# Expert pieces of two chunks by 1024 columns, worked in three groups of two PSUM banks

## The diff under test

A piece becomes two chunks by 1024 columns, so every row of it is a run of 4 KB. A piece is still 1 MB, a pair still has 24 pieces, and there are still 12 places. A pair is now worked in three groups: columns 0 to 1023 of w1, columns 1024 to 2047 of w1, and w2. A group takes four steps of two chunks each; in a step TensorE runs each chunk against the left 512 columns into bank 0 and the right 512 into bank 1, so both banks are open through the whole group, and both are read at its end. TensorE waits for `lins` before it writes the biases of the second group and before the first product of w2, and for `y_taken` before the first biases of the next pair.

`put_back` of a pair moves into the next pair: half of it stands between the first and the second group, the other half one step later, and after the last pair both halves stand behind the loop. It no longer adds up in banks 4 to 7 but writes each pair of 256-column blocks into bank 2 or 3 (`summed`), and VectorE adds it from there to the residual, times gate2, eight operations of 128 x 256 in a pair (`add_put`). The b2 sums are added to the residual once, ahead of pair 0. The stage on VectorE behind the experts goes. The b2 matmuls in `mixture` are split in two columns blocks each.

The diff, cut to its core:

```diff
@@ moe_piece, moe_load
-        return at.rearrange("p a b -> p (a b)").rearrange("p (k c) -> p k c", k=4)
+        return at.rearrange("p a b -> p (a b)").rearrange("p (k c) -> p k c", k=2)
...
-        o, h = j // 4, j // 2 % 2
-        name, c = ("w_mlp1", o) if o < 4 else ("w_mlp2", o - 4)
+        g, kk = j // 8, j // 2 % 4
+        name, c = ("w_mlp1", g) if g < 2 else ("w_mlp2", 0)
         w = self.dram[name][0].rearrange("e (c p) n -> e p c n", p=P)
-        src = w[bass.ds(expert, 1), :, 4 * h:4 * h + 4, 512 * c:512 * c + 512]
+        src = w[bass.ds(expert, 1), :, 2 * kk:2 * kk + 2, 1024 * c:1024 * c + 1024]
@@ mixture, TensorE
-        out = [self.bank[o % 2] for o in range(6)]
+        out = self.bank[0:2]
+        summed = lambda d: self.bank[2 + d // 2 % 2][:, S * (d % 2):S * (d % 2) + S]
...
+                def products_of(i, tiles, g, kk, lhs):
+
+                    for m in range(2):
+                        j = 8 * g + 2 * kk + m
+                        pe.wait_ge(landed[j % slots], i * (16 * chunks // slots) + 16 * (j // slots + 1))
+                    for k in (2 * kk, 2 * kk + 1):
+                        for o in range(2):
                             for c, n_cols, m in tiles:
                                 mm = nc.tensor.matmul(out[o][c:c + n_cols, :], lhs[:, k, c:c + n_cols],
-                                                      self.moe_piece(4 * o + 2 * h + m)[:, k % 4, :],
-                                                      start=(o >= 4 and k == 0), stop=(k == KC - 1),
+                                                      self.moe_piece(8 * g + 2 * kk + m)[:, k % 2, 512 * o:512 * o + 512],
+                                                      start=(g == 2 and k == 0), stop=(k == KC - 1),
                                                       skip_group_check=True)
...
+                def put_back(d0):
+
+                    for d in (d0, d0 + 1):
+                        mm = nc.tensor.matmul(summed(d), y[:, P * d:P * d + P], back[:, :], start=(d == d0),
+                                              stop=(d > d0), skip_group_check=True)
+                    mm.then_inc(put_ready.sem, 1)
...
+                def put_second(i):
+
+                    for half in range(2):
+                        pe.wait_ge(put_added.sem, i * 4 + (half + 1))
+                        put_back(4 + 2 * half)
...
+                    taken(i, 0)
+                    if after:
+                        pe.wait_ge(y_taken.sem, i * 2)
+                    biases(0)
+                    products_of(i, tiles, 0, 0, x)
+                    yield
+                    for kk in (1, 2, 3):
+                        products_of(i, tiles, 0, kk, x)
+                        yield
+                    if after:
+                        put_first(i)
+                    pe.wait_ge(lins.sem, i * 4 + 2)
+                    biases(1)
+                    products_of(i, tiles, 1, 0, x)
+                    yield
+                    if after:
+                        put_second(i)
+                    products_of(i, tiles, 1, 1, x)
+                    yield
+                    for half in range(2):
+                        pe.wait_ge(put_added.sem, i * 4 + (3 + half))
+                        turn_hidden(i, half)
+                    products_of(i, tiles, 1, 2, x)
+                    yield
+                    products_of(i, tiles, 1, 3, x)
+                    yield
                     pe.wait_ge(sel_ready.sem, i + 2)
+                    for g in range(2):
+                        taken(i, 1 + g)
+                        gather(g)
+                    pe.wait_ge(lins.sem, i * 4 + 4)
+                    products_of(i, tiles, 2, 0, hid)
...
@@ mixture, ScalarE, end of a pair
+                    act.wait_ge(halves_done.sem, i * 12 + (slots // 2 + 12))
+                    for c in range(2):
+                        nc.scalar.copy(y[:, 512 * c:512 * c + 512], out[c][:, :]).then_inc(y_taken.sem, 1)
@@ mixture, VectorE
+                def gate(i, g):
+
+                    dve.wait_ge(halves_done.sem, i * 12 + (slots // 2 + 4 * g + 4))
+                    for o in range(2):
...
+                def add(source, d):
+
+                    r = self.res[:, d, 0:S]
+                    return nc.vector.scalar_tensor_tensor(r, source, self.mod[:, 5, d, 0:1], r, ALU.mult, ALU.add)
...
+                    gate(i, 0)
+                    select_gated(i, tiles)
+                    select(i + 1, tiles_next)
+                    if after:
+                        add_put(i, 0)
+                        add_put(i, 2)
+                    multiply(i, 0)
+                    yield
+                    if after:
+                        add_put(i, 4)
+                        add_put(i, 6)
...
@@ behind the loops
-        with self.stage() as block:
-            @block.vector
-            def _(dve):
-                for d in range(KC):
-                    nc.vector.scalar_tensor_tensor(self.res[:, d, 0:S], acc(d), self.mod[:, 5, d, 0:1],
-                                                   self.res[:, d, 0:S], ALU.mult, ALU.add)
```

More of the change, by code:

```diff
@@ L1914, in turn_hidden, with biases @@
                                                  act_out[:, q % 2, P * j:P * j + P], ident)
                     mm.then_inc(turned.sem, 1)
[L1917 to L1925, removed]
+                def biases(g):
+                    for o in range(2):
+                        nc.tensor.matmul(out[o][:, :], row_of[:, 2 * g + o, :], b1, start=True, stop=False,
+                                         skip_group_check=True)
@@ L1938, in put_back @@
[L1938 to L1942, removed]
+                    mm.then_inc(halves_done.sem, 1)
+                def put_back(d0):
[3 more added lines that the diff above has]
+                    mm.then_inc(put_ready.sem, 1)
@@ L1947, in _ @@
                         pe.wait_ge(turned_taken.sem, g - 1)
-                    gather(g, 1 - g % 2)
+                    gather(g)
                 for d in range(4, KC):
[L1950 to L1955, removed]
-                    pe.wait_ge(rows_ready.sem, i + 1)
[L1958 to L1966, removed]
-                    pe.wait_ge(sel_ready.sem, i + 2)
[L1968 to L1971, removed]
+                    for t in range(2):
+                        mm = nc.tensor.matmul(acc(d)[:, P * t:P * t + P], b2[:, P * d:P * d + P], comb_t[:, P * t:P * t + P],
+                                              start=(d % 2 == 0 and t == 0), stop=(d % 2 == 1 and t == 1),
+                                              skip_group_check=True)
+                        if t == 1:
+                            mm.then_inc(put_ready.sem, 1)
+                        elif d < slots // 2:
+                            mm.then_inc(halves_done.sem, 1)
@@ L1988, in _ @@
                 with pe.Fori(last_uneven + 1, n) as i:
-                    pair(i, even)
+                    for _ in pair(i, even):
+                        pass
+                taken(n, 0)
+                pe.wait_ge(y_taken.sem, n * 2)
+                put_first(n)
+                put_second(n)
             @block.scalar
@@ L2005, in _ @@
                 for g in range(4):
                     act.wait_ge(turned.sem, g + 1)
-                    take(x[:, 2 * g:2 * g + 2, :], 1 - g % 2)
+                    take(x[:, 2 * g:2 * g + 2, :], g % 2)
                 with act.Fori(0, n) as i:
[L2009 to L2023, removed]
+                    for _ in pair(i):
+                        pass
@@ new lines, in gate @@
+                def gate(i, g):
+                    dve.wait_ge(halves_done.sem, i * 12 + (slots // 2 + 4 * g + 4))
+                    for o in range(2):
+                        u = out[o][:, :].rearrange("p (c two) -> p two c", two=2)
+                        nc.vector.tensor_scalar(glu[:, o, :], u[:, 0, :], SWIGLU_LIMIT, None, ALU.min).then_inc(glus.sem, 1)
+                        nc.vector.tensor_scalar(lin[:, o, :], u[:, 1, :], SWIGLU_LIMIT + 1, 1 - SWIGLU_LIMIT, ALU.min, ALU.max)\
+                            .then_inc(lins.sem, 1)
@@ new lines, in multiply @@
+                def multiply(i, g):
+                    for o in range(2):
+                        dve.wait_ge(lins.sem, i * 4 + (2 * g + o + 1))
+                        nc.vector.tensor_tensor(lin[:, o, :], lin[:, o, :], glu[:, o, :], ALU.mult).then_inc(mults.sem, 1)
+                    for o in range(2):
+                        dve.wait_ge(mults.sem, i * 4 + (2 * g + o + 1))
+                        dve.wait_ge(sigs.sem, i * 4 + (2 * g + o + 1))
+                        nc.vector.tensor_tensor(act_out[:, o, :], lin[:, o, :], sig[:, o, :], ALU.mult).then_inc(hidden.sem, 1)
@@ L2080, in _ @@
                 with dve.Fori(FIXED // 2, last_uneven) as i:
[L2081 to L2082 removed]
+                    for _ in pair(i, uneven, uneven):
+                        pass
+                for _ in pair(last_uneven, uneven, even):
```

(5 more changed lines are left out.)

129 lines of the change are left out of this document (87 added, 42 removed).

## The computation

```python
logits = (xt @ router_w + router_b).astype(jnp.float32)      # xt: 256 x 1024
top_vals, top_idx = lax.top_k(logits, TOP_K)                 # TOP_K = 4 of 32 experts
top_w = jax.nn.softmax(top_vals, axis=-1)
...
def expert_step(acc, params):
    w1, b1, w2, b2, gate_e = params                          # w1: 1024 x 2048, w2: 1024 x 1024
    u = xt @ w1 + b1
    glu = jnp.minimum(u[:, ::2], SWIGLU_LIMIT)
    lin = jnp.clip(u[:, 1::2], -SWIGLU_LIMIT, SWIGLU_LIMIT)
    a = glu * jax.nn.sigmoid(SWIGLU_ALPHA * glu) * (lin + 1)
    out = a @ w2 + b2
    return acc + gate_e[:, None] * out.astype(jnp.float32), None
...
return x + gate2 * moe_ffn(h2, router_w, router_b, w_mlp1, b_mlp1, w_mlp2, b_mlp2)
```

## Baseline

| | us |
|---|---|
| median of three runs | 2675.03 |
| lowest, highest | 2674.42, 2677.81 |
| span of the profiled execution, first to last instruction | 2670.3 |
| TensorE busy in it (88%) | 2352.0 |
| VectorE busy (34%) | 914.4 |
| ScalarE busy (27%) | 720.6 |
| GpSimd busy (5%) | 136.0 |

### Profiler output for the unedited kernel

One profiled execution on the slowest core, in us unless ns is written; L12 is line 12 of the kernel. 1 busy time (PEld: TensorE's weight loads), 2 busy tenths in 40 slices (PEclk: granted clock), 3 DMA queues, 4 the chain that ended last, 5 costly groups with the idle time before them and its releaser, 6 DMA issues. The chain is left out here.

```text
span 2670.3 us, 37010 instructions
## 1 busy us (share of the span) xinstructions
PE 2352.0 (88%) x14976; PEld 1562.1 (58%) x14976; DVE 914.4 (34%) x1651; ACT 720.6 (27%) x1166; POOL 136.0 (5%) x145
## 2 busy tenths in 40 slices
PE   6988898888888888888899877989999989888997
PEld 4966533333333333333388655668777788557997
DVE  2355311111111111111131566554334441656665
ACT  3354211111111111111142444342121242445333
POOL 0100000000000000000000213100000100111000
PEclk9989799999999999999999988999999989889999
DMA  9645899999999999999933333322331324434472
GB/s 288 168 159 182 289 386 386 387 387 387 387 387 387 387 387 387 387 387 387 384 93 118 131 127 99 107 79 75 103 99 60 107 64 133 135 103 127 150 196 81
DMA packets 449638, 605.52 MB, mean 227 GB/s; under 512 B 15056, under 2 KB 251600, under 8 KB 449392
## 3 DMA queue, kind: packets, MB, share of 16 engines
q1 hardware_dynamic: 449520, 603.84, 65.8%
HBM read 602.74 MB, written 1.05 MB: 226 GB/s over the span
## 5 line engine op out<-in xcount | busy, mean ns | idle before, releaser
L1927 PE MATMUL banks<-moe_ring,moe_x 128*64 128x512 f32 (+1 forms) x1920 | 346.3, 596 | 65.7 <-DMA moe_ring<-in_w_mlp 65.7
L2061 DVE TENSOR_SCALAR moe_glu<-banks 128x256 f32<-128x256 f32 x64 | 27.2, 425 | 872.4 <-PE banks L1927 872.4
L1927 PEld LDWEIGHTS banks<-moe_ring,moe_x 128*64 128x64 f32 (+1 forms) x1920 | 111.9, 126 | 295.9 <-issue 295.9
L2416 PE MATMUL banks<-ff_xhi,ff_whi 128*128 128x512 f32 (+1 forms) x672 | 226.3, 337 | 5.5 <-PEq L235 3.9
L2416 PE MATMUL banks<-ff_xhi,ff_wlo 128*128 128x512 f32 (+1 forms) x672 | 225.9, 336 | 0.0
L2416 PE MATMUL banks<-ff_xlo,ff_whi 128*128 128x512 f32 (+1 forms) x672 | 225.9, 336 | 0.0
L2002 ACT ACTIVATE moe_sig<-moe_glu 128x256 f32<-128x256 f32 x64 | 26.7, 417 | 628.1 <-DVE moe_glu L2061 628.1
L529 DVE TENSOR_TENSOR ff_wlo<-ring,ff_whi 128x2048 fp32r<-128x2048 f32 (+2 forms) x76 | 152.7, 2010 | 114.5 <-ACT ff_whi L520 112.5
L803 PE MATMUL banks<-pr_whi,pr_xhi 128*128 128x256 f32 (+1 forms) x640 | 180.2, 282 | 0.3 <-DVE pr_wlo L529 0.3
L803 PE MATMUL banks<-pr_wlo,pr_xhi 128*128 128x256 f32 (+1 forms) x640 | 180.2, 282 | 0.0
L803 PE MATMUL banks<-pr_whi,pr_xlo 128*128 128x256 f32 (+1 forms) x640 | 180.1, 281 | 0.0
(11 more groups left out here) (466 smaller groups left out, 3964.4 us busy)
## 6 DMA issues: line engine op xcount, KB each, us to landing
moe_ring<-in_w_mlp SPq DMA_DIRECT2D x256, 1024.0 KB, 14.2
ring<-in_w_mlp SPq DMA_DIRECT2D x128, 1024.0 KB, 14.2
ring<-in_w_ada SPq DMA_DIRECT2D x144, 512.0 KB, 4.7
ring<-in_w_ffn_in SPq DMA_DIRECT2D x88, 512.0 KB, 5.2
ring<-in_w_in SPq DMA_DIRECT2D x60, 512.0 KB, 5.1
ring<-in_w_ffn_out SPq DMA_DIRECT2D x48, 384.0 KB, 3.2
ring<-in_w_out SPq DMA_DIRECT2D x24, 512.0 KB, 4.4
ring<-in_w_ffn_out SPq DMA_DIRECT2D x16, 256.0 KB, 3.4
```

Source lines behind the costliest of these rows:

```text
L1927: mm = nc.tensor.matmul(out[o][c:c + n_cols, :], lhs[:, k, c:c + n_cols], self.moe_piece(4 * o + 2 * h + m)[:, k % 4, :], start=(o >= 4 an ...
L2061: nc.vector.tensor_scalar(g, u[:, 0, :], SWIGLU_LIMIT, None, ALU.min).then_inc(glus.sem, 1)
L2416: mm = nc.tensor.matmul(self.bank[2 * (f % 4) + side][:, 0:width], w[:, k, :], xp[:, k, :], start=(k == 0 and term == 0), stop=(k == KC - ...
```

## On the chip

Run time went down by 1.8%.

| | before | after |
|---|---|---|
| median of the four runs taken together with the other kernel, us | 2674.73 | 2629.65 |
| lowest, highest | 2673.31, 2677.81 | 2627.38, 2632.93 |
| span of the profiled execution | 2670.3 | 2627.2 |
| first load issued inside `mixture`, in that execution | 318.58 | 324.46 |
| from there to the start of TensorE's last step | 1013.0 | 966.1 |

The changed kernel takes 0.9824 of the time before, with a 95% interval of 0.9805 to 0.9843: 45.1 us less, where 56 were forecast. It is faster by far more than the 0.2% that can be told from no change, and inside the range.

What follows compares the result with a forecast made beforehand. The rate at which pieces land was taken as the bound; 55.8 - 1.0 + 1.2 = 56.0 us off 2670.3 gives 2614.3, plus 4.7 us for the median: 2619 us, range 2603 to 2645 us (83%).

Steps and rivals of the forecast that it cites:

- the line: Expert-stage loads: a contiguous run costs 9.4 ns plus 37.7 ns per KiB on each engine, 160.0 ns at 4 KiB.
- Rival 4: Expert-stage loads: the cost per run shrinks above 2 KiB, saving only 28 us, 2647 us in all; chance 5%.
- rival 5: Expert-stage loads: 387 GB/s is a ceiling of the memory or its pattern, only the ends move, 2675 us; chance 7%.
- the term 5952 x 160.0 ns: Loads inside `mixture`: 5952 runs of 4 KB per engine take 952.5 us instead of 1008 us, saving 55.8 us.
- The start: Start of the experts: one more bias before the first products frees the first places about 1.0 us later.
- TensorE's chain: TensorE's own work and exposed waits in a pair: 56.8 us, below the stream's 61.5 us.
- each handoff: TensorE's waits between groups: 1.3 us exposed before the next pair, 0.3 us at hidden-value blocks, the others hidden.
- Rivals 2: Expert pairs: TensorE mildly becomes the bound, a pair lasts 62.3 us, gain 41 us, 2634 us; chance 9%.
- 3: Expert pairs: handoffs run in series, a pair lasts 68.0 us, 45 us more, 2720 us; chance 5%.
- The tail: After the last expert piece: put-backs and adds replace the VectorE stage, 10.1 us for 11.3, saving 1.2 us.
- case 1: Expert stage: the faster stream sets the time as forecast, 2604 to 2632 us; chance 74%.

Runs made afterwards that it cites:

- experiment 5: Changed kernel with only the loads of w1's second group taking their rows from the end, so the result is not the reference's: 2627.25 us.
- experiment 6: Changed kernel with w1's second group loaded from the same columns as the first, so the result is not the reference's: 2620.76 us.
- experiment 7: Changed kernel with w1's second group worked from last rows to first, in loads and TensorE alike: median 2621.03 us, ratio 0.9787 to the kernel before.
- experiment 1: The kernel before, unedited, profiled once more: 2684.03 us.
- experiment 2: The changed kernel, unedited, profiled and timed once more: median 2630.42 us, ratio 0.9824 to the kernel before.
- experiment 8: Changed kernel with each of a pair's four bias matmuls run twice: 2625.75 us.
- experiment 9: Changed kernel with each of a pair's four bias matmuls run three times: 2672.15 us.

## Afterwards

### Why the prediction came out as it did

- **The bound and its price were right.** A run of 4 KB costs 2.56 us / 16 = 160.0 ns for each engine, the line's value. The line from 0.5, 1 and 2 KB also held at 8 KB: 2.49 us / 8 = 311 ns, for 9.4 + 8 x 37.7 = 311. Rival 4 (the cost per run shrinks) is out, and rival 5 (a ceiling at 387 GB/s) by 409 and 418. The Trainium skill's reading for 4 KiB rows, 408.7 GB/s ("DMA: Bandwidth & Descriptors", section "iDMA fabric"), agrees with the 409 measured here; the gain by it would have been 54 us, not the 55 of the prediction. The Trainium skill's rule for descriptors in the same page ("Why small descriptors are slow"), by which doubled runs would bring some 2% (an estimate), disagrees with the step from 387 to 409, which is 6%.
- **The step that failed is the term 5952 x 160.0 ns for the whole stream.** It took every piece at the price of its run length alone. The 1.0 us of the start lies ahead of the stretch, so the prediction has the whole 55.8 us for it; it saved 46.9, 8.9 us less. The landings of the pieces say where they went. The last 359 intervals between them took 973.6 us before, 925.4 in the changed kernel and 919.9 in each of experiments 5, 6 and 7, which have no dips. Without dips that is 53.7 us saved, and the price has 359 / 372 x 55.8 = 53.8. So the price was exact, and the dips cost 5.5 us. The other 3.4 us lie at the two ends of the stretch: its first 13 landings gained 0.9 us and not 2.0, and TensorE's last step starts 3.6 us after the last piece is in (taken as the mean of its 16 completion counts) and not 1.4; in the second trace of the kernel before it was 2.8. What makes the dips slow stays open. Under rival 5 I had argued from equal waits of TensorE in w1 and w2 that the place of a piece in memory doesn't matter. That held only for the order that the trace of before could show. That the range had 406 GB/s as its lower rate, which is what the slices from 600 to 900 us make on average, is luck: it was there for another reason.
- **The start.** One bias more in front of the first products was to cost 1.0 us. From TensorE's first bias to the first load issued it takes 318.58 - 313.83 = 4.75 us before and 329.15 - 324.40 = 4.75 in experiment 1, and 324.46 - 318.85 = 5.61 in the changed kernel, again 5.61 in experiment 2: 0.86 us. The other 5.0 of the 5.9 us lie ahead of the first bias, where two executions of the kernel before are 10.6 us apart, and can't be charged to the change. They are why the span fell by only 43.1: the sum of the profile is 5.9 - 46.9 - 1.0 - 1.1 (everything behind) = -43.1. The medians, 45.1 us apart, carry less of this.
- **TensorE's chain was right,** 56.9 for 56.8 us a pair (experiments 8 and 9), and each handoff nearly so: 1.16 for 1.3, 0.24 for 0.3, 0 and 0 for the hidden ones. Rivals 2 and 3 are out: VectorE's adds hold up TensorE nowhere in the steady pairs, and a pair lasts as long as its bytes. That the third bias brings TensorE over the edge says how thin the room is, between 3.4 and 6.9 us a pair.
- **The tail** gave back 0.98 us for 1.2. The put-backs took 4.21 us, for 3.8, and the last adds ended at 1300.55.
- **A bound was added up wrongly.** At 402 GB/s the prediction's own sum gives 2637 us; the 2632 of case 1 belong to 404 GB/s. The measured 2629.65 is inside either, and the whole range doesn't hang on it.

### What to carry to other kernels

Where the queue is full and the pace is set by landing bytes, fit the time of a run of contiguous bytes over the lengths that the trace already has, and price another tiling by it; here the line held from 0.5 to 8 KB. The line also says how much is left: 37.7 ns a KiB with no cost for the run would be 435 GB/s, an estimate from these rows, and runs of 8 KB are at 421. Then make the runs as long as TensorE's spare time allows: the order of work that longer runs force costs nothing while TensorE's chain (56.5 to 56.9 us a pair here) stays below the stream (60.3 to 61.5). Look at the stream in slices short enough to see single pieces: a mean of 406 can be a rate of 410 with holes in it, and the holes went away by loading the same bytes in another order.

### What the runs showed of the hardware that I had not expected

- With a full queue, going from the last rows of one half of the columns to the first rows of the other half stretched a piece from 2.56 to as much as 3.8 us, in some pairs and not in others. In two executions of the changed kernel the large ones were in the same pairs, 1, 2, 3 and 5; with two DMAs a piece some were in others. Reversing the rows or staying in the same columns removed it. The cause is open.
- The time up to the first load inside `mixture` ends between 318.58 and 329.15 us in executions of the same kernel. The mean granted clock between 262 and 330 us (1.00 is 2.4 GHz, 0.50 is 1.2 GHz) is 0.80 in the former and 0.67 in the latter, but also 0.80 in the changed kernel's, which came at 324.46; so the clock alone doesn't order them.
